# Gate weights between the projections, delta blocks on SyncE, and a reordered first normalisation in a hybrid decoder block

**Trace summary.** The page is one execution under the profiler, slowest core; times in us unless marked ns, Lnnn a source line. Parts: engine busy times, 40 slices in busy tenths (PEclk is TensorE's granted clock), DMA queues, the critical chain, the costliest instruction groups (busy, mean ns, idle before and its releaser), DMA issues. The chain is left out here.

```text
span 1014.6 us, 13463 instructions; the slowest of 8 cores (996.4 to 1014.6 us)
## 1 busy us (share of the span) xinstructions
PE 796.8 (79%) x5186; PEld 580.7 (57%) x5186; DVE 549.3 (54%) x1173; ACT 251.1 (25%) x534; POOL 314.2 (31%) x293
## 2 busy tenths in 40 slices
PE   1697999999869777999989788776667676677766
PEld 1487998999869666888874386332222222222222
DVE  5824666668923004676662373756565555564444
ACT  3534343422222202223321113211112121211111
POOL 6420021100000004888950032443334343232420
PEclk9999899999989887999999999888887988787789
DMA  7173122332087720011078939999999999999994
GB/s 201 54 80 74 44 52 66 69 70 83 1 236 225 246 73 12 30 36 40 26 250 287 328 110 335 331 343 328 344 331 340 331 338 340 328 341 333 337 332 183
DMA packets 64675, 200.63 MB, mean 198 GB/s; under 512 B 31188, under 2 KB 37844, under 8 KB 46692
## 3 DMA queue, kind: packets, MB, share of 16 engines
q0 software_dynamic: 18432, 134.23, 39.1%
q1 hardware_dynamic: 27316, 61.71, 20.9%
q10 hardware_dynamic: 18864, 3.84, 1.9%
HBM read 194.21 MB, written 5.55 MB: 197 GB/s over the span
## 5 line engine op out<-in xcount | busy, mean ns | idle before, releaser
L1527 PE MATMUL peer_acc<-peer_rows,peer_diag 128*128 128x512 f32 x176 | 92.2, 685 | 40.7 <-ACT peer_diag L1567 40.7
L1527 PE MATMUL peer_acc<-vT,peer_diag 128*128 128x512 f32 x168 | 91.6, 695 | 34.6 <-ACT peer_diag L1567 34.6
L1527 PE MATMUL peer_acc<-kT,peer_diag 128*128 128x512 f32 x168 | 88.6, 676 | 37.3 <-ACT peer_diag L1567 37.3
L1527 PEld LDWEIGHTS peer_acc<-peer_rows,peer_diag 128*128 128x128 f32 x176 | 38.0, 221 | 94.6 <-ACT peer_diag L1567 48.4
L1527 PEld LDWEIGHTS peer_acc<-vT,peer_diag 128*128 128x128 f32 x168 | 36.8, 225 | 87.2 <-issue 44.0
L1527 PEld LDWEIGHTS peer_acc<-kT,peer_diag 128*128 128x128 f32 x168 | 35.5, 218 | 89.1 <-ACT peer_diag L1567 47.2
L1619 DVE SCALAR_TENSOR_TENSOR peer_rows<-peer_rows,h_own 128x1024 f32<-128x1024 f32 x44 | 53.3, 1224 | 53.8 <-DMA peer_rows<-in_peer_uv,peer_idx 53.7
L535 PE MATMUL kv_m<-hT_hi,kv_wh 128*128 128x348 f32 x360 | 82.1, 337 | 0.0
L1619 DVE SCALAR_TENSOR_TENSOR vT<-vT,h_own 128x1024 f32<-128x1024 f32 x42 | 51.0, 1223 | 55.8 <-DMA vT<-in_peer_uv,peer_idx 55.8
L1489 POOL DMA_INDIRECT peer_rows<-in_peer_uv,peer_idx x44 | 48.8, 1108 | 101.1 <-PE peer_acc L1527 84.1
L1619 DVE SCALAR_TENSOR_TENSOR kT<-kT,h_own 128x1024 f32<-128x1024 f32 x42 | 51.1, 1225 | 48.7 <-DMA kT<-in_peer_uv,peer_idx 48.7
(11 more groups left out here) (326 smaller groups left out, 1435.9 us busy)
## 6 DMA issues: line engine op xcount, KB each, us to landing
own_wg<-in_w_gates SPq DMA_DIRECT2D x8, 1024.0 KB, 8.7
w_kv<-in_w_kv SPq DMA_DIRECT2D x15, 512.0 KB, 4.7
own_w<-in_w_own SPq DMA_DIRECT2D x12, 512.0 KB, 6.4
kT<-in_x SPq DMA_DIRECT2D x8, 512.0 KB, 5.3
w_own<-in_w_own SPq DMA_DIRECT2D x8, 512.0 KB, 6.0
vT<-in_w_branches SPq DMA_DIRECT2D x1, 4096.0 KB, 21.5
mix_w_out<-in_w_out SPq DMA_DIRECT2D x1, 4096.0 KB
kT<-in_w_query SPq DMA_DIRECT2D x4, 1024.0 KB, 26.7
```

The source lines that it names most:

```text
L1527: last = nc.tensor.matmul(ACC[:, c, :], DIAG[s % DIAGS][:], ROWS[s % RING][:, D + c * 512:D + (c + 1) * 512], start=False, stop=s == SLOTS ...
```

**Old kernel.**

| | us |
|---|---|
| median of 3 runs | 1015.23 |
| profiled execution, its own time | 1016.37 |
| its span on the slowest core (core 2) | 1014.6 |
| spans of the eight cores | 996.4 to 1014.6 |
| first normalisation (core 2) | 0 to 55.5 |
| keys and values | 55.5 to 280.8 |
| own projections and gates | 280.8 to 382.9 |
| TensorE / VectorE / ScalarE busy | 796.8 / 549.3 / 251.1 |

**Task.**

```python
h = layer_norm(concat([meta, x]), ln0_g, ln0_b)            # 16 + 1024 rows of 1024
proj = h @ w_in                                            # pool 512, q k v 3072, z 1024, b 8, a 8, gates 2048
y_a = multiscale_pool(xp) @ w_br_pool
q, k, v = silu(causal_conv4(qkv))
o = gated_delta_rule_chunked(l2(q), l2(k), v, sigmoid(b), g(a))   # 8 heads of 128, chunks of 64
y_b = (rms(o) * onorm_g * silu(z)) @ w_br_delta
merged = sigmoid(gate_pool) * y_a + sigmoid(gate_delta) * y_b
h = layer_norm(ALPHA * h + merged @ w_out, ln1_g, ln1_b)[:, 16:]
# PEER: product keys give 8 x 16 of 16384 experts per row
hid = einsum(peer_u[idx], h); out = einsum(gelu(hid) * gate, peer_v[idx])
return layer_norm(ALPHA * h + out, ln2_g, ln2_b)
```

**Change tried.** In the first normalisation the row tiles 1 and 2 are asked for ahead of the mask, gain and bias; four row buffers and four result buffers stand in place of three and two; the bias is added three tiles behind the statistics in place of one, and the high and low parts are taken four behind in place of three. In the keys and values phase, round 11 moves to block 11, round 13 to block 12, and rounds 14 and 15 to block 13, so that block 14 has none. In the own phase there are five block buffers in place of six and seven gate buffers in place of four; SyncE asks for a gate block after every second projection block, and it, in place of ScalarE, loads the first four delta blocks, at the end.

```diff
--- before.py
+++ after.py
@@ -177,36 +177,36 @@
 def embed_norm_phase(nc, k, io):
 
 
-    LAG = 3
+    BIAS_LAG, LAG, TURNED, XBUFS, HBUFS = 3, 4, 3, 4, 4
     with Phase(nc, "ln0") as ph:
         room = [k[n][:].rearrange("p c h t -> p (c h t)") for n in ("KT", "VT")]
-        X = [room[0][:, u * D:(u + 1) * D] for u in range(3)]
-        H = [room[0][:, (3 + u) * D:(4 + u) * D] for u in range(2)]
+        X = [room[0][:, u * D:(u + 1) * D] for u in range(XBUFS)]
+        H = [room[0][:, (XBUFS + u) * D:(XBUFS + 1 + u) * D] for u in range(HBUFS)]
         gain, bias, mask = room[1][:, 0:D], room[1][:, D:2 * D], ph.sb("mask", [P, TILES])
         stats, mv = ph.sb("stats", [P, NH, 6]), ph.sb("mv", [P, 2])
         std, rstd, shift = ([ph.sb(f"{n}{u}", [P, 1]) for u in range(2)] for n in ("std", "rstd", "shift"))
-        TP = [ph.ps(f"t{u}", [P, DB, P]) for u in range(LAG)]
+        TP = [ph.ps(f"t{u}", [P, DB, P]) for u in range(TURNED)]
         wba, LG = ph.sb("wba", [P, DB, 16]), [ph.ps(f"logits{u}", [P, 512]) for u in range(2)]
-        consts_in, x_in, wba_in = ph.sem("consts_in"), ph.sems("x_in", 3), ph.sem("wba_in")
+        consts_in, x_in, wba_in = ph.sem("consts_in"), ph.sems("x_in", XBUFS), ph.sem("wba_in")
         sig = {n: ph.sem(n) for n in ("var", "std", "rstd", "normed", "gained", "h", "t", "hi", "lo", "window", "ident", "ba_hi", "ba_lo", "ba_mm", "ba_rows")}
         own, made = ph.sem("dve_own"), ph.sem("made")
         masks = Masks(nc, k, made, ph.sb("same16", [P, P]), ph.sb("same32", [P, P]))
         block = ph.block()
         rows_of = lambda n: N_META if n == 0 else P
         first_of = lambda n: 0 if n == 0 else N_META + (n - 1) * P
-        h_of = lambda n: k["h_own"] if n == TILES - 1 else H[n % 2]
-
-        logits_at = {LAG + -(-(BOUNDS[c + 1] - N_META) // P): c for c in range(PIECES - 1)}
+        h_of = lambda n: k["h_own"] if n == TILES - 1 else H[n % HBUFS]
+
+        logits_at = {TURNED + -(-(BOUNDS[c + 1] - N_META) // P): c for c in range(PIECES - 1)}
         LAST = max(logits_at) + 1
 
         @block.sync
         def _(sp):
             for n in range(TILES):
-                if n >= 3:
-                    sp.wait_ge(sig["normed"], n - 2)
+                if n >= XBUFS:
+                    sp.wait_ge(sig["normed"], n - XBUFS + 1)
                 r, t0 = rows_of(n), first_of(n)
-                sp.dma_start(X[n % 3][0:r, :], io["x"][t0:t0 + r, :]).then_inc(x_in[n % 3], 16)
-                if n == 0:
+                sp.dma_start(X[n % XBUFS][0:r, :], io["x"][t0:t0 + r, :]).then_inc(x_in[n % XBUFS], 16)
+                if n == 2:
                     sp.dma_start(mask[:], io["row_mask"]).then_inc(consts_in, 16)
                     sp.dma_start(gain[:], row_bcast(io["ln0_g"])).then_inc(consts_in, 16)
                     sp.dma_start(bias[:], row_bcast(io["ln0_b"])).then_inc(consts_in, 16)
@@ -220,8 +220,8 @@
             ch = Chain(dve, own)
 
             def statistics(n):
-                r, x = rows_of(n), X[n % 3]
-                dve.wait_ge(x_in[n % 3], 16 * (n // 3 + 1))
+                r, x = rows_of(n), X[n % XBUFS]
+                dve.wait_ge(x_in[n % XBUFS], 16 * (n // XBUFS + 1))
                 for s in range(NH):
                     ch.mark(nc.vector.bn_stats(stats[0:r, s, :], x[0:r, s * 512:(s + 1) * 512]))
 
@@ -250,7 +250,7 @@
             def lo_part(n):
                 r, cols = rows_of(n), slice(first_of(n), first_of(n) + rows_of(n))
                 dve.wait_ge(sig["hi"], n + 1)
-                nc.vector.tensor_tensor(k["hT_lo"][:, :, cols], TP[n % LAG][:, :, 0:r], k["hT_hi"][:, :, cols].bitcast(F32),
+                nc.vector.tensor_tensor(k["hT_lo"][:, :, cols], TP[n % TURNED][:, :, 0:r], k["hT_hi"][:, :, cols].bitcast(F32),
                                         ALU.subtract).then_inc(sig["lo"], 1)
 
             for n in range(TILES + LAG):
@@ -264,8 +264,8 @@
                     lo_part(n - LAG)
                 if n < TILES:
                     scales(n)
-                if 1 <= n <= TILES:
-                    add_bias(n - 1)
+                if BIAS_LAG <= n < TILES + BIAS_LAG:
+                    add_bias(n - BIAS_LAG)
 
         @block.scalar
         def _(act):
@@ -274,18 +274,18 @@
                 act.wait_ge(sig["var"], n + 1)
                 nc.scalar.activation(std[u][0:r], std[u][0:r], ACT.Sqrt).then_inc(sig["std"], 1)
                 act.wait_ge(sig["rstd"], n + 1)
-                if n >= 2:
-                    act.wait_ge(sig["t"], n - 1)
-                nc.scalar.activation(h_of(n)[0:r, :], X[n % 3][0:r, :], ACT.Identity, bias=shift[u][0:r], scale=rstd[u][0:r]).then_inc(sig["normed"], 1)
+                if n >= HBUFS:
+                    act.wait_ge(sig["t"], n - HBUFS + 1)
+                nc.scalar.activation(h_of(n)[0:r, :], X[n % XBUFS][0:r, :], ACT.Identity, bias=shift[u][0:r], scale=rstd[u][0:r]).then_inc(sig["normed"], 1)
 
             def hi_part(n):
                 r, cols = rows_of(n), slice(first_of(n), first_of(n) + rows_of(n))
                 act.wait_ge(sig["t"], n + 1)
                 if n == TILES - 2:
-                    nc.scalar.copy(k["hT_win"][:, :, 0:LEAD], TP[n % LAG][:, :, P - LEAD:P]).then_inc(sig["window"], 1)
+                    nc.scalar.copy(k["hT_win"][:, :, 0:LEAD], TP[n % TURNED][:, :, P - LEAD:P]).then_inc(sig["window"], 1)
                 if n == TILES - 1:
-                    nc.scalar.copy(k["hT_win"][:, :, LEAD:WIN], TP[n % LAG][:]).then_inc(sig["window"], 1)
-                nc.scalar.copy(k["hT_hi"][:, :, cols], TP[n % LAG][:, :, 0:r]).then_inc(sig["hi"], 1)
+                    nc.scalar.copy(k["hT_win"][:, :, LEAD:WIN], TP[n % TURNED][:]).then_inc(sig["window"], 1)
+                nc.scalar.copy(k["hT_hi"][:, :, cols], TP[n % TURNED][:, :, 0:r]).then_inc(sig["hi"], 1)
 
             for n in range(LAST + 4):
                 if LAG <= n < LAG + TILES:
@@ -321,13 +321,13 @@
         def _(pe):
             pe.wait_ge(sig["ident"], 1)
             for n in range(LAST):
-                if n >= LAG:
-                    pe.wait_ge(sig["lo"], n - LAG + 1)
+                if n >= TURNED:
+                    pe.wait_ge(sig["lo"], n - TURNED + 1)
                 if n < TILES:
                     r, h = rows_of(n), h_of(n)
                     pe.wait_ge(sig["h"], n + 1)
                     for b in range(DB):
-                        last = nc.tensor.transpose(TP[n % LAG][:, b, 0:r], h[0:r, b * P:(b + 1) * P], k["ident"][0:r, 0:r])
+                        last = nc.tensor.transpose(TP[n % TURNED][:, b, 0:r], h[0:r, b * P:(b + 1) * P], k["ident"][0:r, 0:r])
                     last.then_inc(sig["t"], 1)
                 if n in logits_at:
                     c = logits_at[n]
@@ -375,7 +375,7 @@
     decay_block = {2 * m + 2: m for m in range(PAIRS)}
     gram_block = {2 * m + 3: m for m in range(PAIRS)}
     DECAY_AT, GRAM_AT = (5, 6, 7), (2, 4, 6)
-    rounds_at = {10: range(1, 8), 11: range(8, 11), 12: range(11, 13), 13: range(13, 15), 14: range(15, BLK)}
+    rounds_at = {10: range(1, 8), 11: range(8, 12), 12: range(12, 14), 13: range(14, BLK)}
     with Phase(nc, "kv") as ph:
         W = k["w_kv"]
         WH = [ph.sb(f"wh{u}", [P, DB, P], F32R) for u in range(2)]
@@ -748,8 +748,8 @@
     N = len(OWN_KINDS)
     place = [OWN_KINDS[:n].count(kind) for n, kind in enumerate(OWN_KINDS)]
     q_at = lambda n: place[n] if 0 <= n < N and OWN_KINDS[n] == "q" else None
-    AHEAD, BUFS = len(k["w_own"]), 6
-    GATE, GBUFS = 256, 4
+    AHEAD, BUFS = len(k["w_own"]), 5
+    GATE, GBUFS = 256, 7
     GATES = 2 * D // GATE
     with Phase(nc, "own") as ph:
         k["w_own"] += [ph.sb(f"w{u}", [P, DB, P]) for u in range(AHEAD, BUFS)]
@@ -796,8 +796,12 @@
             for n in range(BUFS, N):
                 sp.wait_ge(sig["mm"], n - BUFS + 1)
                 load_block(sp, k, io, "w_own", n)
-            for g in range(GATES):
-                load_gates(g)
+                if n % 2 and n < N - 1:
+                    load_gates((n - BUFS) // 2)
+            load_gates(GATES - 1)
+            sp.wait_ge(z_stored, 16 * SLOTS_16 * PAIRS)
+            for c in range(DELTA_RING):
+                load_inverse(sp, k, io, c)
 
         @block.gpsimd
         def _(pool):
@@ -890,10 +894,6 @@
             exp(eq[:], eq[:]).then_inc(sig["q_exp"], 1)
             exp(rq[:], lnq[:]).then_inc(sig["q_exp"], 1)
             for g in range(GATES):
-                if g == 0:
-                    act.wait_ge(z_stored, 16 * SLOTS_16 * PAIRS)
-                if g < DELTA_RING:
-                    load_inverse(act, k, io, g)
                 act.wait_ge(sig["gates"], g + 1)
                 nc.scalar.activation(k["merge_gates"][:, g * GATE:(g + 1) * GATE], MG[g % 2][:, 0:GATE], ACT.Sigmoid).then_inc(sig["sigmoid"], 1)
 
```

**After the run.** The kernel now needs 2.2% more time.

The changed kernel takes 1039.47 us (median of 4 runs, 1034.14 to 1041.99) against 1016.44 us (median of 4, 1014.0 to 1018.13) for the kernel before: a ratio of 1.0222, 95% interval 1.0175 to 1.0268, or 23.0 us slower. The forecast was 1019 us, 1009 to 1028. The side to which it leaned, slower with a chance of 0.49, came out; the size did not.

What follows compares the result with a forecast made beforehand. Phases parted by all-engine barriers, so three add up: normalisation, paced by VectorE before, +16, keys and values -0.5, own phase -12, together +3.5 us on 1015.2; predicted 1019 us, range 1009 to 1028.

Steps and rivals of the forecast that it cites:

- The ring in the first normalisation: First normalisation: bias add, transposes, copy and subtraction of one tile in series, about 5.7 us a tile, +11 us over eight.
- ScalarE's copy of logits: First normalisation: ScalarE's copy of logits now stands in the same series of steps, +3 us.
- The stage as a whole: First normalisation: +11 us for steps in series, +3 logits copy, +4 late loads, -2 early row tiles, together +16 us.
- a net 2: Start of first normalisation: +4 us for constants and row tile 3 landing later, -2 for rows 1 and 2 sooner.
- Keys and values: Keys and values phase: the last round (1.3 + 1.3 us) moves forward and partly pushes the convolution there, -0.5 us.
- The own phase: Own phase: gates gain 17 us at best, projections lose an estimated 5, together -12 us.
- 27.6 at best: Own phase, gates: without the waits and at the last gates' 3.45 us each they would take 27.6 us.
- the forecast's best was 17: Own phase, gates: -17 us at best, with TensorE's waits gone and the gate matmuls at the last gates' pace.
- the two terms it names: Own phase, gates: TensorE's 12.7 us idle while ScalarE issues delta loads, and gate matmuls going from 32.8 to 27.6 us.
- The stores: Own phase, projections: the small z stores share the queue with gate weights and projection blocks, within the estimated +5 us.
- The bytes: Own phase, projections: 7 MB of gate weights share the queue with projection blocks and small stores, within the estimated +5 us.
- the projections' term: Own phase, projections: shared queue and one block buffer less, estimated at +5 us.

**Why the prediction was right about the side and wrong about the size.**

The main cause of the measured +23.0 us is the first normalisation. It takes 76.2 us in place of 55.8, and with that stage alone put back as it was the kernel took 1.0026 of the time before in place of 1.0222, so the stage makes about 20 us. The rest is the own phase, which lost a little where the forecast had it win 12. Taking the low part four tiles behind the statistics while the bias is added three behind puts bias add, transposes, high copy and low subtraction of one tile in series on engines that run in order: two bias adds start 5.97 us apart where they were 4.34 apart. With the parts five tiles behind the distance is 4.34 again, and the stage ends 10.4 us sooner.

- **The ring in the first normalisation, forecast as about 5.7 us a tile: right**, measured at 5.97. It gave 12 us between the ends of the second and of the last bias add (24.65 to 66.71 after, 18.96 to 48.81 before), where the forecast had 11 for the ring and 3 for ScalarE's copy of logits; that copy shows in the last turn alone, 7.10 us long, as about 1 us.
- **The stage as a whole, forecast +16, measured +20.4.** The start was mis-sized: the second bias add ended 5.7 us later, where the forecast had a net 2 (a loss of 4 for late constants and the late row tile 3, a gain of 2 for the early row tiles 1 and 2). The first bias add now stands behind the statistics of row tile 3 in place of row tile 1; VectorE stood 2.5 us for that tile's load and began the bias add at 17.06 in place of 13.84. It then took 3.45 us in place of 1.27, a term that the forecast did not have (its rows are in the last section). The order of the loads is not to blame: with the parts five tiles behind the second bias add ended at 24.91, and with the constants asked for first again besides at 26.65. Another 2.4 us, for which the forecast had nothing, came between the last bias add and the next stage (9.1 against 6.7), where TensorE, idle for 4.1 us just before, took 1.94 us for the last eight transposes (1.07 before) and 0.49 for a logits matmul at first (0.32 before).
- **Keys and values, forecast -0.5: borne out as small, not measured apart.** The stage took 218.1 in place of 220.8. In the later runs it took 216.8 to 219.6 with this part and 218.3 without it, so a gain of 0.5 can't be told from the spread.
- **The own phase, forecast -12, measured +8.2: this is the step that failed.** Its gates behaved as forecast: they fell from 46.5 to 33.6 us, and to 29.1 on the two cores granted the full clock there, against a forecast of 27.6 at best; with the first stage put back they took 29.6, a gain of 16.9 where the forecast's best was 17 (the two terms it names add up to 12.7 + 5.2 = 17.9). The projections were forecast at +5 and came to +21.1 (51.6 to 72.7), or to +18 to +19 in the three later runs with the same own phase, which as a whole was 0.4 to 2.5 us longer than before.
  - **The stores.** ScalarE issues small stores of the inverse's blocks between the projections' copies; in the forecast they were a share of the bytes. In the trace they are a hold on an engine: with gate blocks in the queues at the same time, two issues in a row take 7.6 and 5.9 us (6.9 to 7.9 and 4.6 to 6.1 over the eight cores), the projection's copy waits behind them, and TensorE stands for 10.7 us. Leaving nineteen of the twenty stores out took 12.7 us off the projections, and moving nearly all gate loads behind the stores, with all work done, took 9.9.
  - **The bytes**, which the forecast priced too low. The stretch moves 17.7 MB in place of 13.7, and the DMA engines were already busy for 0.85 of it before. With the stores left out TensorE still waited 5.5 us for projection blocks behind gate blocks, and with the gate loads late the DMA engines were busy for 0.93 of a stretch that was 9.5 us longer than before.
  - **Not tried apart:** what share five block buffers in place of six have in it, and the clock: the same matmuls were busy for 58.70 us at a granted clock of 0.72, and for 48.92 at 0.93 before; the granted clock was lowest where TensorE stood for the stores (0.50 from 318.3 to 327.0). How much of the added time it makes by itself stays open.
- **The sum.** +16 - 0.5 - 12 was +3.5; the stages gave +20.4 - 2.7 + 8.2 + 2.7 = +28.6 as means over the cores of two traces; the measured times differ by 23.0. The traced execution after was the longest of its four (1041.99 us, the shortest 1034.14), with six cores' gates at 35.1 us where the three later runs with the same own phase had 29.1 to 30.3. The +2.7 of the stages behind stays unexplained; they took 627.7 to 630.4 in the later runs. Of the 25 us between +3.5 and +28.6, 16 are the projections' term and 4 each the first stage and the gates.

So the own phase's two parts point opposite ways. Delta block loads moved from ScalarE to SyncE, alone, gave a ratio of 0.9911 to the kernel before, with projections and gates together at 87.8 us (98.1 before). With gate loads among the projection blocks, and the buffers that go with them, the ratio was 1.0026 and the two took 100.6 us. With the gate loads moved behind nearly all stores it was 0.9915 and 91.4 us, no better than with no gate load among the projection blocks at all.

**What to carry to other kernels.**

When a software pipeline's distances are changed, follow one tile through all engines for one turn and ask how many turns lie between an operation and the one that needs its result on the same in-order engine: with two turns between bias add and subtraction a tile cost 4.34 us here, with one turn 5.97, with the same larger number of buffers in both. A DMA issue in an engine's program can be a wait of that engine (here 0.4 us, or 7.6 with gate blocks in the queues), so before bringing large loads forward, look which engine issues small transfers in that stretch and what stands behind them. Look also how busy the DMA engines are there already: at 0.85 there was little to gain here, and even behind the stores the early gate loads bought nothing over leaving them where they were. Giving the stores to an engine with nothing behind them was not tried.

**What the runs showed of the hardware that was not expected.**

An issue of a 32 KB store (64-byte runs) from ScalarE's queue took 0.4 to 0.5 us where nothing else moved. Beside 512 KB block loads alone (the kernel before, and the same with the delta blocks on SyncE) most of the issues that the timelines show singly took 0.5 to 2.8 us, and four took 3.3 to 5.9. Where 1 MB gate loads from SyncE were in the queues too (the kernel after), the two longest single issues of each core took 6.9 to 7.9 and 4.6 to 6.1 us. From the kernel before, core 2, a pair where the DMA engines were idle, and a single one:

```profile
308.35 0.89 ACTq L865 DMA_DIRECT2D z_skewed<-z_blocks  x2
```
```profile
294.23 2.33 ACTq L865 DMA_DIRECT2D z_skewed<-z_blocks  x1
```

The Trainium skill, DMA: Bandwidth & Descriptors, section "Queues, rings and completion order", says that each DMA engine takes turns between the queues at packet granularity; the rows here do not show these turns, only how long the issues held ScalarE.

VectorE's bias add (two SBUF inputs) of 16 rows took 3.45 us where it takes 1.27 to 1.28, in the one place where GpSimd's multiplies ran back to back (after, core 4):

```profile
12.25 10.47 POOL L317 TENSOR_TENSOR kT<-kT,vT 16x1024 f32<-16x1024 f32 x4 [2.27 <-issue]
...
17.06 3.45 DVE L247 SCALAR_TENSOR_TENSOR kT<-vT,ln_mask,kT 16x1024 f32<-16x1024 f32 x1
...
23.37 1.28 DVE L247 SCALAR_TENSOR_TENSOR kT<-vT,ln_mask,kT 128x1024 f32<-128x1024 f32 x1
```

GpSimd's four multiplies fill 12.25 to 22.72; the bias add at 17.06 is the slow one, the one at 23.37, behind them, is not. The Trainium skill, SBUF — State Buffer, section "SBUF: two separate sides", says that a VectorE operation with two SBUF inputs and a GpSimd operation that reads SBUF hold their shared ports in turn for a whole instruction; the rows agree, with 2.2 us lost where one multiply takes 2.35. The run with the parts five tiles behind and the constants late has the same 3.45 us in the same place. With the constants first, an operation of VectorE on one column that otherwise takes 0.16 us took 1.55 twice, and ended at 17.78 and 21.55 us, where GpSimd's multiplies ended at 17.77 and 21.54.

The same gates, with no gap in them, took 35.1 us on six cores and 29.1 on two. Core 4 and core 2 after, the stretch of the gates: start and end, length, busy time and instructions of PE, PEld, DVE, ACT and POOL, then the granted clock, DMA share and GB/s:

```profile
373.00:408.00 35.00, 33.80 (x130) 28.28 (x128) 1.25 (x5) 7.81 (x15) 0.00 (x0) 0.81 0.18 60
```
```profile
365.50:394.60 29.10, 27.81 (x130) 24.15 (x128) 1.25 (x5) 7.80 (x15) 0.00 (x0) 1.00 0.22 68
```

The granted clock was 0.81 on the one and 1.00 on the other. In both, TensorE had been paused by ScalarE's stores during the projections, where the granted clock was 0.72 and 0.83. In the three later runs with the same pauses the gates took 29.1 to 30.3 us on every core, so what decides the level that the gates get was not settled here. The price is in the rows, 6 us.
